# Three key/value chunks in the first norm, direct weight tiles among the query tiles, norm modulation on ScalarE

## The diff under test

The stream of a layer is put in another order. Three chunks of key/value columns are multiplied in turn in the first norm, so three tiles to each group of columns; the third chunk goes to the small banks `ps4` and `ps7` (`bank_s` and a new `bank_m`). The direct tiles 13, 14, 16, 18, 20, 22 stand between query tiles. The gate logits, the compression and the spread of the gates use `bank_s` and `bank_m` in place of banks of the large chunks. ScalarE, not VectorE, multiplies by scale and adds shift in both norms. `ROOM` gets another deal: up to tile 27 of layer 0 it holds 30 halves of `w_ada` (52 before), and tiles 45 to 50 hold 21 (none before). In `head_out`, one matmul of 512 columns for the compressed branch replaces four of 128.

```diff
-T_KV, T_GL, T_CMP1, T_CMP2 = 0, 12, 13, 17
-T_Q, T_U0, T_POOL, T_PASS2, T_MLP = 18, 26, (32, 37), 44, 52
+T_KV, KV_CHUNKS = 0, 3
+T_Q0, T_Q1 = (12, 15, 17, 19), (21, 23, 24, 25)
+T_GL, T_CMP1, T_CMP2 = 13, (14, 16, 18, 20), 22
+T_U0, T_POOL, T_PASS2, T_MLP = 26, (32, 37), 44, 52
...
-DIRECT = (12, 13, 14, 15, 16, 17, 32, 37)
+DIRECT = (13, 14, 16, 18, 20, 22, 32, 37)
...
-RAW_AFTER = {1: 6, 2: 16, 3: 24}
+RAW_AFTER = {1: 6, 2: 10, 3: 18}
...
-ATT_SPLIT = [t for t in range(8, T_MLP) if t not in DIRECT]
-ROOM = {7: 3, 8: 3, 9: 3, 10: 3, 11: 4, 12: 4, 13: 6, 14: 2, 18: 3, 19: 1, 20: 4, 21: 3, 22: 1, 23: 3} \
-    | {t: 3 for t in range(24, T_MLP) if t not in DIRECT} | {26: 1, 27: 2}
+ATT_SPLIT = [t for t in range(10, T_MLP) if t not in DIRECT]
+ROOM = ({10: 3, 11: 3, 12: 4, 15: 4, 17: 4, 19: 3, 21: 1, 23: 1, 24: 2, 25: 2, 26: 1, 27: 2}
+        | {t: 3 for t in ATT_SPLIT if t >= 28} | {45: 4, 47: 4, 49: 4},
+        {10: 1, 11: 1, 12: 3, 15: 3, 17: 3, 19: 3, 21: 1, 23: 1, 24: 2, 25: 2, 26: 1, 27: 2, 28: 3, 29: 3, 30: 3})
...
             def norm(which, t0):   # ScalarE
...
+                    act.wait_ge(bank.full.sem, bank.full.at(here, use + 1))
+                    for i in range(2):
+                        k = 2 * j + i
+                        last = act.activation(bufa[:, j % 2, i * T:(i + 1) * T], bank.tile[:, i * T:(i + 1) * T],
+                                              ACT.Identity, bias=mod[:, 2 * which - 2, k:k + 1],
+                                              scale=mod[:, 2 * which - 1, k:k + 1])
+                    last.then_inc(bank.free.sem, 1)
...
                 for j in range(8):   # VectorE
...
                     if first and j % 2 == 0:
-                        q = j // 2 * 2 * GROUP
-                        ada_sums(range(q + (8 if j == 0 else 0), q + 11))
...
+                        g = j // 2
+                        q, tiles = 2 * GROUP * g, (0, 1) if g == 0 else (3 * g - 1, 3 * g, 3 * g + 1)
+                        ada_sums(range(q + (8 if g == 0 else 0), q + 10))
+                        for i, t in enumerate(tiles):
+                            split_lo(t0 + t, 0)
+                            split_lo(t0 + t, 1)
+                            ada_sums(range(q + 10 + 2 * i, q + (16 if t == tiles[-1] else 12 + 2 * i)))
...
-                    for i in range(2):
-                        k = 2 * j + i
-                        last = dve.tensor_scalar(bufa[:, j % 2, i * T:(i + 1) * T],
-                                                 bank.tile[:, i * T:(i + 1) * T],
-                                                 mod[:, 2 * which - 1, k:k + 1],
-                                                 mod[:, 2 * which - 2, k:k + 1], ALU.mult, ALU.add)
-                    last.then_inc(bank.free.sem, 1)
...
-                norm(1, T_KV, C_KV)
-                for t in range(8, 12):
...
-                gate_logits()
-                hidden(0)
-                gates_turn()
...
-                hidden(1)
-                for t in range(18, 26):
...
+                norm(1, T_KV, (chunk(C_KV), chunk(C_KV + 1), window_chunk()))
+                for i, t in enumerate((*T_Q0, *T_Q1)):
...
+                    tile(t, chunk(C_Q + i // 4), h_rows(g), g == 0, g == 3, lambda t=t: middle(t))
+                    if t == 12:
+                        gate_logits()
+                        kv_turn(1)
+                        hidden(0)
+                    if t == 15:
+                        kv_turn(2)
+                        hidden(1)
+                    if t == 17:
+                        hidden(2)
                     if t == 19:
...
+                        hidden(3)
```

More of the change, by code:

```diff
@@ L74 @@
 MIX_AT = (33, 34, 38, 39)
+SPREAD_AT = (30, 31, 33, 34) + tuple(T_MLP + 12 + 4 * i for i in range(4))
 def done_before(o, ups, m):
@@ L187, in ada_schedule @@
     assert q == len(ADA)
[L188 to L193, removed]
+    return sums
+ADA_SUMS = ada_schedule()
 SCALE_GROUPS = [g for g in range(len(ADA) // GROUP) if ADA[g * GROUP].vec in (SC1, SC2)]
+GATE_GROUPS = [g for g in range(len(ADA) // GROUP) if ADA[g * GROUP].vec in (G1, G2)]
 CV = {"pool_scale": 0, "q_gain": 8, "k_gain": 9, "pe": 12}
@@ L370, in chunk_bank, with mod_groups, gate_turn @@
             return 2 * (c % 2) + tok
+        def mod_groups(layer, which, j):
+            group = next(g for g in SCALE_GROUPS
+                         if ADA[g * GROUP][:3] == (layer, (SC1, SC2)[which - 1], j // 2 * 4))
+            return SCALE_GROUPS.index(group) + 1
+        def gate_turn(layer, n):
+            return next(i for i, g in enumerate(GATE_GROUPS)
+                        if ADA[g * GROUP][:3] == (layer, (G1, G2)[n // 4], n % 4 * 4))
         def step_of(n):
@@ L416, in _, with chunk, window_chunk, tile @@
             here = Place()
-            def tile(t, c, rows, first, last, between=None):
+            def chunk(c):
+                out = []
+                for tok in range(TOKS):
+                    b = chunk_bank(c, tok)
+                    out.append((ps[b], chunk_free[b].sem, chunk_free[b].at(here, c // 2)))
+                return out
+            def window_chunk():
+                return [(bank.tile, bank.free.sem, bank.free.at(here, uses["kv"]))
+                        for bank, uses in ((bank_s, S_USE), (bank_m, M_USE))]
+            def tile(t, banks, rows, first, last, between=None):
                 h = half_of(t)
@@ L465, in norm_turn, with norm @@
                 mm.then_inc(bank.full.sem, 1)
-            def norm(which, t0, c):
+            def norm(which, t0, chunks):
                 split = 8 * (which - 1)
@@ L473, in norm @@
                 for g in range(4):
-                    for i in range(2):
+                    for i, banks in enumerate(chunks):
                         def between(g=g, i=i):
@@ L478, in between @@
                                 pe.wait_ge(h_ready.sem, h_ready.at(here, split + 2 * g + 2))
-                        if g < 3:
+                        t = t0 + len(chunks) * g + i
+                        if g < 3 and i < 2:
                             norm_turn(which, 2 * g + 2 + i)
+                        if t == 11 and which == 1:
+                            kv_turn(0)
                         if i == 0:
                             pe.wait_ge(h_ready.sem, h_ready.at(here, split + 2 * g + 1))
-                        tile(t0 + 2 * g + i, c + i, h_rows(g), g == 0, g == 3, between)
+                        tile(t, banks, h_rows(g), g == 0, g == 3, between)
             def stage_turn(bank, use, st, tok, n, stage=None):
@@ L529, in hidden @@
                     .rearrange("p (n s) -> p n s", s=CMP_LEN)
[L530 to L535, removed]
+                loaded(t)
+                for j in range(16):
+                    pos = piece % 2 * 16 + j
+                    mm = pe.matmul(bank_m.tile[0:KV * NC, i * P:(i + 1) * P], blk[:, :, pos],
+                                   raw[t % 4][:, j * P:(j + 1) * P],
                                    start=(pos == 0), stop=(pos == CMP_LEN - 1))
[L537 to L540, removed]
+                if piece < 3:
+                    mm.then_inc(raw_free[t % 4].sem, 1)
+                else:
+                    mm.then_inc(bank_m.full.sem, 1)
             def hidden_turn():
[L545 removed]
+                pe.wait_ge(bank_m.free.sem, bank_m.free.at(here, M_USE["hidden turned"]))
                 for i in range(2):
[L547 to L548 removed]
+                    mm = pe.transpose(bank_m.tile[:, i * P:(i + 1) * P], bufa[:, 0, i * P:(i + 1) * P], ident)
+                mm.then_inc(bank_m.full.sem, 1)
             def cmp_out():
[L552 to L554 removed]
+                pe.wait_ge(bank_m.free.sem, bank_m.free.at(here, M_USE["cmp out"]))
                 loaded(T_CMP2)
@@ L582, in cmp_scores @@
                         o = (q * REP + r) * NC
-                        mm = pe.matmul(bank_s.tile[:, o:o + NC], qT[:, q, g * REP + r, :], kcT[:, g, 0:NC],
+                        mm = pe.matmul(bank_m.tile[:, o:o + NC], qT[:, q, g * REP + r, :], kcT[:, g, 0:NC],
                                        start=True, stop=True)
-                mm.then_inc(bank_s.full.sem, 1)
+                mm.then_inc(bank_m.full.sem, 1)
             def scores(n):
@@ L626, in head_out @@
                         pe.matmul(o, val[:, kb, b, g * DH:(g + 1) * DH], pT[:, n % 2, i * P:(i + 1) * P],
-                                  start=(i == 0), stop=False)
-                mm = pe.matmul(o, vcmp[:, g, :], pcT[:, r * P:(r + 1) * P], start=False, stop=True)
+                                  start=(r == 0 and i == 0), stop=False)
                 if r == REP - 1:
-                    mm.then_inc(bank_b.full.sem, 1)
+                    pe.wait_ge(bank_s.free.sem, bank_s.free.at(here, S_USE[f"cmp probs {u}"] + 1))
+                    pe.matmul(bank_b.tile[:], vcmp[:, g, :], pcT[:], start=False, stop=True)\
+                        .then_inc(bank_b.full.sem, 1)
             def attention_side(t):
```

(109 more changed lines are left out.)

314 lines of the change are left out of this document (143 added, 171 removed).

## The program it belongs to

```python
mod = (cond @ w_ada[l] + b_ada[l])[:, None, :]           # c is 1 x 2048, w_ada[l] is 2048 x 12288
sh1, sc1, g1, sh2, sc2, g2 = jnp.split(mod, 6, axis=-1)
h = rmsnorm(x, norm_g[l, 0]) * (1.0 + sc1) + sh1
proj = h @ w_in[l]
u, q, kc, vc, ksl, vsl, kwn, vwn, gl = jnp.split(proj, pts, axis=-1)
a_out = pool_mixer(u, w_pool[l], pool_scale[l])          # causal means over 2, 4, 8, 16 tokens, then a mix
o_out = nsa_mixer(q, kc, vc, ksl, vsl, kwn, vwn, gl, q_gain[l], k_gain[l], pe_cmp[l], w_cmp1[l], w_cmp2[l])
x = x + g1 * (jnp.concatenate([a_out, o_out], axis=-1) @ w_out[l])
h2 = rmsnorm(x, norm_g[l, 1]) * (1.0 + sc2) + sh2
gate, up = jnp.split(h2 @ w_gate_up[l], 2, axis=-1)
x = x + g2 * ((jax.nn.silu(gate) * up) @ w_down[l])
```

## The kernel as it stood

| | |
|---|---|
| time, median of 3 (lowest to highest) | 2337.21 us (2336.16 to 2343.33) |
| the profiled execution's own time, its span | 2338.46 us, 2336.7 us |
| TensorE busy (matmuls) | 2169.1 us, 93% of the span |
| VectorE busy | 1694.2 us, 73% |
| ScalarE busy | 947.1 us, 41% |
| split tiles | 352 (2816 matmuls on each of lines 436, 440, 441, over 8) |
| TensorE's waits in 0 to 330 us for the norm's staging on VectorE (L1211) | 72.2 us |
| in 131 to 282 us, TensorE idle before the hi x hi matmuls of the split tiles (L436, h_hi) | 36.9 us |
| start of the second layer's first norm | about 1235 us |

### Its profile

The page is one execution under the profiler, slowest core; times in us unless marked ns, Lnnn a source line. Parts: engine busy times, 40 slices in busy tenths (PEclk is TensorE's granted clock), DMA queues, the critical chain, the costliest instruction groups (busy, mean ns, idle before and its releaser), DMA issues.

```text
span 2336.7 us, 26277 instructions
## 1 busy us (share of the span) xinstructions
PE 2169.1 (93%) x9868; PEld 1778.4 (76%) x9868; DVE 1694.2 (73%) x2450; ACT 947.1 (41%) x1336; POOL 202.9 (9%) x388
## 2 busy tenths in 40 slices
PE   2566899989999999999998999998999999999999
PEld 2455687778788888888886878887878888888887
DVE  7986898878757788789787686567976455555555
ACT  2231444444334444443444344444443443344343
POOL 3211111101101111111110110000100000000000
PEclk9788999999999999999998999999999999999999
DMA  9968877748857888888884784444975555555554
GB/s 402 383 229 288 318 262 302 265 149 309 314 198 288 323 317 314 322 307 324 314 314 173 283 308 143 160 165 148 340 280 194 196 183 197 188 190 189 190 196 145
DMA packets 110493, 590.71 MB, mean 253 GB/s; under 512 B 12448, under 2 KB 13088, under 8 KB 63904
## 3 DMA queue, kind: packets, MB, share of 16 engines
q1 hardware_dynamic: 54640, 386.55, 45.8%
q0 software_dynamic: 55296, 201.35, 23.0%
q10 hardware_dynamic: 432, 1.13, 0.1%
HBM read 586.88 MB, written 2.10 MB: 252 GB/s over the span
## 4 chain that ended last, share of the span: by engine, by line
PE 76%; DVE 10%; DMA 8%; issue 5%; ACT 1%; POOL 0%; DVEq 0%; ACTq 0%; POOLq 0%
PE ps L436 23%; PE ps L441 23%; PE ps L440 23%; DMA ada<-w_ada 7%; DVE ada L1149 3%; DVE w_lo L1125 3%; PE ps L593 1%; PE ps L626 1%; PE ps L726 1%; DMA qT<-w_ada 1%; DMA raw<-stream 1%; PE ps L668 1%; PE ps L463 1%; PE ps L628 0%; DVE bufa L1237 0%
## 5 line engine op out<-in xcount | busy, mean ns | idle before, releaser
L1125 DVE TENSOR_TENSOR w_lo<-raw,w_hi 128x1024 fp32r<-128x1024 f32 x704 | 846.3, 1222 | 339.8 <-ACT w_hi L828 339.4
L828 ACT ACTIVATE w_hi<-raw 128x1024 fp32r<-128x1024 f32 x704 | 734.1, 1058 | 673.5 <-PE ps L441 625.1
L436 PE MATMUL ps<-w_hi,h_hi 128*128 128x512 f32 x1920 | 776.5, 404 | 44.1 <-issue 18.9
L441 PE MATMUL ps<-w_hi,h_lo 128*128 128x512 f32 x1920 | 756.7, 394 | 0.0
L440 PE MATMUL ps<-w_lo,h_hi 128*128 128x512 f32 x1920 | 756.4, 394 | 0.0
L436 PEld LDWEIGHTS ps<-w_hi,h_hi 128*128 128x128 f32 x1920 | 366.7, 191 | 127.9 <-issue 30.8
L440 PEld LDWEIGHTS ps<-w_lo,h_hi 128*128 128x128 f32 x1920 | 366.4, 191 | 79.3 <-issue 5.3
L441 PEld LDWEIGHTS ps<-w_hi,h_lo 128*128 128x128 f32 x1920 | 365.6, 190 | 78.7
L436 PE MATMUL ps<-w_hi,a_hi 128*128 128x512 f32 x896 | 357.4, 399 | 1.2 <-DVE w_lo L1125 1.2
L441 PE MATMUL ps<-w_hi,a_lo 128*128 128x512 f32 x896 | 349.8, 390 | 0.0
L440 PE MATMUL ps<-w_lo,a_hi 128*128 128x512 f32 x896 | 349.6, 390 | 0.0
(11 more groups left out here) (155 smaller groups left out, 1089.6 us busy)
## 6 DMA issues: line engine op xcount, KB each, us to landing
raw<-stream SPq DMA_DIRECT2D x360, 1024.0 KB, 4.9
ada<-w_ada POOLq DMA_DIRECT2D x338, 512.0 KB, 5.8
qT<-w_ada POOLq DMA_DIRECT2D x12, 512.0 KB, 11.9
gate<-w_ada POOLq DMA_DIRECT2D x10, 512.0 KB, 10.2
raw<-stream SPq DMA_DIRECT2D x4, 896.0 KB, 6.3
kT<-w_ada POOLq DMA_DIRECT2D x6, 512.0 KB, 10.7
val<-w_ada POOLq DMA_DIRECT2D x6, 512.0 KB, 10.8
uc<-w_ada POOLq DMA_DIRECT2D x6, 512.0 KB, 10.8
```

The costliest lines, as they stand in the source:

```text
L436: mm = pe.matmul(ps[b][:], xh, whi[s][:, k, :], start=begin, stop=False)
L441: mm = pe.matmul(ps[b][:], xl, whi[s][:, k, :], start=False, stop=end)
L828: act.activation(whi[h % 4][:].rearrange("p k c -> p (k c)"), raw[t % 4][:, a * 1024:(a + 1) * 1024], ACT.Copy).then_inc(hi_ready.sem, 1)
L1125: dve.tensor_tensor(wlo[h % 4][:].rearrange("p k c -> p (k c)"), raw[t % 4][:, a * 1024:(a + 1) * 1024], whi[h % 4][:].rearrange("p k c -> ...
```

## Forecast, written ahead of the run

VectorE was taken to set the pace, with TensorE needing about as long from the first norm to tile 26. Terms: 59 - 19 + 4 - 3 = 41 us less, so 2296 us, between 2276 and 2318.

## Measured

About level: a run takes 0.47% less time than it did.

The changed kernel took 2328.35 us (median of 10, 2323.81 to 2331.89), the kernel before in the same runs 2339.38 us (2333.59 to 2345.08). The ratio is 0.9953 with a 95% interval of 0.9940 to 0.9967: faster by 11 us. The prediction was 2296 us, 43 us less than the kernel before. The two profiled executions have spans of 2336.7 and 2322.0 us, 14.7 us apart, more than the 11 us of the medians, since the profiled execution of the changed kernel was the fastest of its ten (2323.81 us).

The account below looks back on a forecast made before the run.

Parts of the forecast that it names:

- The first norm would end near 132 us, perhaps 3 us later, as modulation leaves VectorE: First norm, layer 0: splits add about 7 us to VectorE, modulation takes about 7 off; TensorE's lower clock may cost 3.
- The stretch from the norm's end to tile 26, 149 us, would shrink to 90: Layer 0, norm's end to tile 26: losing 22 halves and three tiles saves 59 us; TensorE needs 75 to 83 us.
- Up to tile 44 nothing would change: Layer 0 up to tile 44: three halves a period stay and VectorE sets the pace as before.
- The tail would give back 19 us: Tiles 45 to 50: 21 moved halves at 1.28 us, 27 us on VectorE, some 8 in idle time, 19 given back.
- Layer 1 would gain about 4 us: Same stage of layer 1: a smoother stage gains about 4 us.
- The prediction's case for a slower end: TensorE's lower clock limits the first norm and halves put off to tiles 45 to 50 delay the second: about 2350 us.

## Looking back

### Why the prediction was wrong

The main cause of the outcome: the change moves 22 of the 96 halves of conditioning weights that the attention stage of layer 0 sums from the stage's front to its end, 21 of them to its tail, and there VectorE's work on them and its waits for three buffers took more than the prediction gave them. The front, from the first norm's last `h_lo` to the first scores, fell from 135.8 to 95.7 us. The tail, from the last scores to the last update of x, took 60.8 us before, with TensorE busy for 60.76 of them, and 97.0 us after, with TensorE busy for 69.2 and VectorE for 78.4: the kernel gave back 36 of the 44 us that it had gained. In the chain of what ended last, transfers of `w_ada` take none of the tail before and 66% of it after. With a fourth buffer (and half of the condition vector left out to make room) the tail took 83.1 us, and the kernel 2300.56 us in place of 2328.35. The table has the whole stage, from the last `h_lo` of the first norm to the last update of x, in eight kernels (us; one profiled execution of each, the last column being the first less the next two).

| kernel | stage | VectorE busy | VectorE waits for w_ada | rest |
|---|---|---|---|---|
| before | 345.1 | 284.9 | 33.2 | 27.0 |
| before, new deal alone | 346.0 | 284.1 | 31.4 | 30.5 |
| changed | 331.9 | 277.5 | 32.4 | 22.0 |
| changed, no period of four in the tail | 329.5 | 277.4 | 28.0 | 24.1 |
| changed, scale and shift back on VectorE | 327.3 | 277.5 | 28.3 | 21.5 |
| changed, old deal put back | 347.5 | 278.2 | 40.8 | 28.5 |
| before, four buffers | 327.5 | 283.5 | 16.4 | 27.6 |
| changed, four buffers | 311.4 | 276.6 | 5.9 | 28.9 |

VectorE's work falls by 7.4 us with the change, which is about the splits of the three tiles that went into the first norm (six of 1.2 us). The other 5.8 of the 13.2 us by which the stage is shorter stand in its waits and in the rest. No part brought them alone: with the new deal alone the stage took 346.0 us (the kernel 2331.14 us, 0 to 10 less than before, though the profiled execution took 2339.5), with the new order and the old deal 347.5 us (the kernel 2345.79 us). The first norm gives 5.4 us back. VectorE isn't the only limit of the stage: TensorE was busy for 307 of its 345 us before and for 288 of 332 after. What a fourth buffer does is seen in the same table: half of the waits go in the kernel before and most in the changed one, and 18 to 20 us of the stage with them; the kernel before took 2308.65 us with it and the changed one 2300.56. The single matmul of 512 columns and the other banks were not run apart, so their share stays open.

Point by point:

- *The first norm would end near 132 us, perhaps 3 us later, as modulation leaves VectorE.* It ended 5.4 to 6.2 us later. VectorE spends six splits more there, 7.0 us, and lost 7.9 us of scale and shift, but its waits for `h_hi`, which ScalarE makes from them, rose from 2.4 to 8.9 us: each pair of column blocks takes it 4.46 us with scale and shift on ScalarE and 4.64 with them on VectorE. With scale and shift back on VectorE, and the staging of the next block ahead of `h_lo` again, the norm ended 1.4 us later and the kernel took 2324.01 us, no different. This step failed: the prediction took all the work that left VectorE for saved and put the wait for ScalarE at nothing. One scale-and-shift takes 554 ns on ScalarE and took 538 on VectorE. By the Trainium skill, "ScalarE: Activation LUTs", section "What ACT_TABLE_LOAD costs", an ACTIVATE of 256 columns with two pointer operands is an estimate of 0.59 us; the trace's 0.55 us nearly agrees.
- *The stretch from the norm's end to tile 26, 149 us, would shrink to 90.* It shrank to 102 (tile 26's first transpose moved from 281.0 to 240.7 us, the norm's end from 132.2 to 138.4). The mechanism was right, fewer halves let TensorE go on (with the new deal alone in the kernel before, the stretch to the first scores fell from 135.8 to 105.1 us), and the term was too large by 12 us. VectorE still waited 10.9 us for halves there and 9.6 us for ScalarE's copies, and from 210 to 220 us TensorE was busy for 2.96 us only, behind VectorE.
- *Up to tile 44 nothing would change.* Nearly so: 133.4 us from tile 26 to the last scores, where it was 137.1.
- *The tail would give back 19 us.* It gave back 36. The sum took VectorE's 27 us of added work less 8 us of idle time, and left out that a half must come round through three buffers first: VectorE waited 19.2 us for halves there. With a fourth buffer the tail took 83.1 us, 22 more than the 60.8 before, and so the term without that wait was nearly right; the ring put 14 us on top, 97.0 us in all. With three buffers and at most three halves in a tile's period (the change has four in tiles 45, 47 and 49) the tail took 83.6 us too, but the stretch ahead of it grew by 10 us. The prediction had read those waits in the front and had not carried them along with the halves. This is the step that failed and cost most, 17 us.
- *Layer 1 would gain about 4 us.* From its first norm to the end it took 1096.3 us before and 1095.1 after. The rest of layer 0 gained 5.7 us (761.5 to 755.8), which was in no term. It took 761.8 us with the old deal put back, 759.9 with the new deal alone, 759.6 with scale and shift back on VectorE, and 752.3 in the kernel before with four buffers; one profiled execution of each doesn't single out a cause, and it stays open.

The forecast was 41 us of gain, the two profiled executions are 14.7 us apart. The 26 us between are 3 for the norm, 12 for the front, 17 for the tail and 3 for layer 1, less 4 gained up to the last scores and 6 in the rest of layer 0, which no term had. The prediction's case for a slower end, that the halves put off to the tail would hold up the second norm in full (about 2350 us), had the right place at too high a price.

### What to carry to other kernels

Before work is moved within a stage, add up the stage's work and waits on the engine that orders it; here most of what stayed in the stage came back in another stretch, and what shortened it was work that left (three tiles' splits, 7 us) and waits that ended (with a fourth buffer, 18 to 20 us of the stage). Waits for a ring of buffers can move with the loads: here they did, and a period with more halves than buffers waited out a whole turn, so price a moved load at the ring's turn and not at its operation alone. An operation given to an idle engine saves little where the full engine's next operation needs its result: here 1.4 us of 7.9.

### What the runs showed of the hardware

The stage's `w_ada` halves landed a median 5.9 us after their issue in the changed kernel, both with three buffers and with four, while the DMA engines went from 279 to 299 GB/s over the stage and from 276 to 338 in the tail: more transfers in flight raised the rate and hardly slowed the single one (a median of 6.3 and 6.6 us in the tail). In the kernel before the median rose from 5.0 to 5.5 us with the fourth buffer, and the rate from 279 to 294 GB/s. TensorE's granted clock fell in the pauses of the tail: it was 0.57 in the stretch from 414 to 424 us of the changed kernel, where TensorE was busy for 2.94 of 10 us, after 1.00 in the ten before; level 1.00 is 2.4 GHz and 0.50 is 1.2 GHz.
